# First mixer: three output projections as split fp32r products, with the weights rounded on ScalarE and their lower parts made on GpSimd

**Profile.** One profiled execution on the slowest core, in us unless ns is written; L12 is line 12 of the kernel. 1 busy time (PEld: TensorE's weight loads), 2 busy tenths in 40 slices (PEclk: granted clock), 3 DMA queues, 4 the chain that ended last, 5 costly groups with the idle time before them and its releaser, 6 DMA issues. The chain is left out here.

```text
span 2522.7 us, 34246 instructions
## 1 busy us (share of the span) xinstructions
PE 2373.0 (94%) x13937; PEld 1577.1 (63%) x13937; DVE 1142.7 (45%) x2374; ACT 674.9 (27%) x1213; POOL 22.5 (1%) x38
## 2 busy tenths in 40 slices
PE   8999999989999888888898879999999999999998
PEld 6786777874222222222222236889999999888887
DVE  5657973131111111111111116238887776788887
ACT  2125564020000000000000002324454444454444
POOL 1000000000000000000000000000000000000000
PEclk9999999989999999999989989899999999999999
DMA  5365556737999999999999991324775555777775
GB/s 172 107 217 172 177 171 203 242 140 300 405 428 428 428 428 427 428 427 428 428 428 428 428 369 35 133 84 140 222 228 175 179 174 178 249 241 243 242 242 162
DMA packets 205420, 677.03 MB, mean 268 GB/s; under 512 B 15072, under 2 KB 137200, under 8 KB 180336
## 3 DMA queue, kind: packets, MB, share of 16 engines
q1 hardware_dynamic: 205296, 675.30, 72.3%
HBM read 657.40 MB, written 17.83 MB: 268 GB/s over the span
## 5 line engine op out<-in xcount | busy, mean ns | idle before, releaser
L549 PE MATMUL ps<-u,ring 128*128 128x272 f32 x1248 | 298.7, 395 | 4.1 <-DVE ring L387 2.9
L984 PE MATMUL ps<-ring,tokens 128*34 128x512 f32 x1248 | 273.6, 593 | 16.6 <-DMA ring<-in_w_up 16.6
L549 PEld LDWEIGHTS ps<-u,ring 128*128 128x128 f32 x1248 | 233.1, 190 | 55.8 <-issue 8.7
L2019 PE MATMUL ps<-m_hi,row_hi 128*128 128x256 f32 x1024 | 256.4, 288 | 0.8 <-ACT peer_s L2085 0.8
L1162 DVE TENSOR_TENSOR first_room<-first_room,ps 98x512 f32<-98x512 f32 x32 | 21.8, 682 | 505.7 <-PE ps L984 505.7
L2019 PE MATMUL ps<-m_lo,row_hi 128*128 128x256 f32 x1024 | 250.7, 283 | 0.0
L984 PE MATMUL ps<-extra_early,tokens 128*34 128x512 f32 x752 | 197.4, 676 | 14.7 <-DMA extra_early<-in_w_gate 11.8
L984 PEld LDWEIGHTS ps<-ring,tokens 128*34 128x34 f32 x1248 | 72.2, 112 | 215.2 <-issue 185.5
L1001 PE MATMUL ps<-ring,first_room 128*34 128x512 f32 x768 | 179.6, 614 | 25.5 <-DVE first_room L1166 23.0
L2019 PEld LDWEIGHTS ps<-m_hi,row_hi 128*128 128x128 f32 x1024 | 195.7, 191 | 1.6 <-issue 1.0
L2019 PEld LDWEIGHTS ps<-m_lo,row_hi 128*128 128x128 f32 x1024 | 196.1, 191 | 0.0
(11 more groups left out here) (398 smaller groups left out, 3015.7 us busy)
## 6 DMA issues: line engine op xcount, KB each, us to landing
ring<-in_w_down SPq DMA_DIRECT2D x48, 2048.0 KB, 22.4
ring<-in_w_up SPq DMA_DIRECT2D x47, 2048.0 KB, 24.5
ring<-in_w_gate SPq DMA_DIRECT2D x31, 2048.0 KB, 24.7
extra_early<-in_w_gate SPq DMA_DIRECT2D x31, 2048.0 KB, 18.5
ring<-in_w_in SPq DMA_DIRECT2D x36, 1024.0 KB, 5.4
extra_early<-in_w_up SPq DMA_DIRECT2D x16, 2048.0 KB, 25.7
extra_early<-in_w_down SPq DMA_DIRECT2D x16, 2048.0 KB, 25.4
rows<-in_peer_u SPq DMA_DIRECT2D x64, 512.0 KB, 3.7
```

Source lines behind the costliest of these rows:

```text
L549: last = pe.matmul(bank[:, 0:T], wt[:, k, c:c + P], src[:, k, :], start=k == 0, stop=k == kt - 1)
L984: last = pe.matmul(s.ps[HALF * j:HALF * j + CAP, 2 * c + u % 2, :], s.tokens[:, 2 * (u // 2) + k, :], rows[k][:, 1024 * c + 512 * j:1024 * ...
L2019: pe.matmul(out, hi[:, P * k:P * k + P], m[:, k, :], start=k == 0 and m is s.m2_hi, stop=False)
```

**Timings so far.**

| | us |
|---|---|
| median of 3 runs (lowest, highest) | 2525.04 (2524.93, 2525.8) |
| profiled execution, its own time | 2524.76 |
| its span, first to last instruction | 2522.7 |
| TensorE busy | 2373.0 (94%) |
| VectorE busy | 1142.7 (45%) |
| ScalarE busy | 674.9 (27%) |
| GpSimd busy | 22.5 (1%) |

**Reference program.**

```python
c = jax.nn.silu(layer_norm(c, conf_ln_g[l], conf_ln_b[l]))
branch_conf = jnp.einsum('btc,cd->btd', c, w_conf_out[l])          # 1024 x 1024
...
y = bidir_ssd(xs, dt_raw, ssm_dt_bias[l], ssm_a_log[l], Bs, Cs, ssm_d[l]).reshape(b, Lt, SSM_INNER)
y = rms_norm(y * jax.nn.silu(z), w_ssm_norm[l])
branch_ssm = jnp.einsum('btc,cd->btd', y, w_ssm_out[l])            # 2048 x 1024
merged = gates[..., :D_MODEL] * branch_conf + gates[..., D_MODEL:] * branch_ssm
h = h + jnp.einsum('btd,de->bte', merged, w_out[l])                # 1024 x 1024
hn = rms_norm(h, w_norm_ffn[l])
h = h + expert_choice_ffn(hn, w_router[l], w_exp_gate[l], w_exp_up[l], w_exp_down[l])   # 16 experts
```

**Patch.** Each part of eight products (1024 x 128 weights) becomes three times eight fp32r products: upper weights x upper activations, upper weights x lower activations, lower weights x upper activations. ScalarE rounds the weights into one of two buffers (`w_hi`), GpSimd subtracts that from the weights in their own slot (`t1_lower`), ScalarE rounds the activations and VectorE makes their lower parts. The new tensors take room that is free by then, among it places into which expert blocks were fetched early: four of those blocks are now fetched later. `HALF_UNIT` and the order of the tiles stay as they are.

```diff
--- before.py
+++ after.py
@@ -103,9 +103,9 @@
 
         return self.add(w.rearrange("(k p) n -> p k n", p=P)[:, :, c0:c0 + n], kt, n)
 
-    def view(self, i):
+    def view(self, i, slots=None):
         src, a, b = self.units[i]
-        return self.slots[:, (i + self.first) % RING, 0:a * b].rearrange("p (a b) -> p a b", a=a)
+        return (self.slots if slots is None else slots)[:, (i + self.first) % RING, 0:a * b].rearrange("p (a b) -> p a b", a=a)
 
     def load(self, sp, i):
         if i >= RING:
...
@@ -251,6 +255,22 @@
     for k, unit in enumerate(ada):
         w.freed[unit] = (ada_done, k + 1)
     first_pair_tile = pos["z", 0]
+    parts, parts_of = [], {}
+    for t, (kind, _, unit, c) in enumerate(tiles):
+        if kind in ("conf", "ssm", "out"):
+            parts_of[t] = []
+            for k0 in range(0, IT if kind == "ssm" else KT, KT):
+                parts_of[t].append(len(parts))
+                parts.append((unit, k0, c))
+    def weights_of(n, slots=None):
+        unit, k0, c = parts[n]
+        return w.view(unit, slots)[:, k0:k0 + KT, c:c + P]
+    def upper_part(n):
+        return s.w_hi[:, n % 2, :].rearrange("p (k c) -> p k c", k=KT)
     square_rows = s.xbc[:, :, :].rearrange("p k t -> p (k t)")[:, 0:KT * T].rearrange("p (k t) -> p k t", k=KT)
     lngrid = s.cpad[:, :, 0:T]
     dt, a, cs = s.dt, s.a, s.cs
@@ -282,6 +302,9 @@
             pool.memset(s.cb[:, :, :], 0.0).then_inc(masks, 1)
             pool.wait_ge(cb_out, GROUPS)
             pool.memset(s.decay[:, :, :], 0.0).then_inc(clean, 1)
+            for n in range(len(parts)):
+                pool.wait_ge(w_hi, n + 1)
+                pool.tensor_tensor(weights_of(n, s.t1_lower), weights_of(n), upper_part(n).bitcast(F32), ALU.subtract).then_inc(w_lo, 1)
 
         @block.sync
         def _(sp):
@@ -289,7 +312,7 @@
             for q in range(2):
                 sp.dma_start(s.h[:, 4 * q:4 * q + 4, :], hT[:, 4 * q:4 * q + 4, :]).then_inc(h_in[q], 16)
             sp.dma_start(s.small[:, :], s.d["small"]).then_inc(small_in, 16)
-            before = {tiles[pos["ssm", m]][2]: m - 1 for m in range(1, 5)}
+            before = {tiles[pos["ssm", m]][2]: m + 1 for m in range(1, 3)}
             for i in range(len(w.units)):
                 w.load(sp, i)
                 if i == ada[-1] + RING:
@@ -300,21 +323,23 @@
                 if i in before:
 
                     sp.wait_ge(pair_done, PAIRS)
-                    sp.wait_ge(y_mid, IT)
                     s.load_expert_unit(sp, 0, AHEAD + before[i])
                 if i == tiles[pos["conf", 0]][2]:
                     sp.dma_start(s.w_router[:, :, :], s.d["w_router"].rearrange("(k p) e -> p k e", p=P)).then_inc(s.router_in, 16)
             sp.wait_ge(tiled, pos["ssm", KT - 1] + 1)
             for u in range(AHEAD - 1):
                 for part in range(2):
                     s.load_expert_unit(sp, 0, u, part)
             s.load_expert_unit(sp, 0, AHEAD - 1, 0)
+            s.load_expert_unit(sp, 0, AHEAD)
             sp.wait_ge(tiled, pos["out", 3] + 1)
             s.load_expert_unit(sp, 0, AHEAD + 4)
             sp.wait_ge(tiled, pos["out", 7] + 1)
+            s.load_expert_unit(sp, 0, AHEAD - 1, 1)
+            s.load_expert_unit(sp, 0, AHEAD + 1)
             s.load_expert_unit(sp, 0, AHEAD + 5)
-            s.load_expert_unit(sp, 0, AHEAD - 1, 1)
 
         @block.vector
         def _(dve):
@@ -379,6 +404,15 @@
                 dve.wait_ge(z_done, m + 1)
                 dve.wait_ge(y_out, m + 1)
                 dve.scalar_tensor_tensor(s.xbc[:, m, :], s.xbc[:, m, :], 0.5, s.zs[:, m, :], ALU.mult, ALU.mult).then_inc(y_mid, 1)
+            def lower_y(m):
+                dve.wait_ge(y_hi, m + 1)
+                dve.scalar_tensor_tensor(s.y_lo[:, m, :], s.xbc[:, m, :], s.col("ssm_norm")[:, m:m + 1],
+                                         s.y_hi[:, m, :].bitcast(F32), ALU.mult, ALU.subtract).then_inc(y_lo, 1)
+            def lower_m(m):
+                dve.wait_ge(m_hi, m + 1)
+                dve.tensor_tensor(s.u_lo[:, m, :], s.u[:, m, :], s.m_hi[:, m, :].bitcast(F32), ALU.subtract).then_inc(m_lo, 1)
 
             def gate_z(m):
 
@@ -484,12 +518,21 @@
                 dve.scalar_tensor_tensor(s.conf[:, k, :], s.conf[:, k, :], s.col("ln_g")[:, k:k + 1], s.std[:, :],
                                          ALU.mult, ALU.mult).then_inc(scaled, 1)
             store_ada(HALVES - 1)
+            for k in range(KT):
+                dve.wait_ge(c_hi, k + 1)
+                dve.tensor_tensor(s.conf_lo[:, k, :], s.conf[:, k, :], s.conf_hi[:, k, :].bitcast(F32), ALU.subtract)\
+                   .then_inc(c_lo, 1)
             for m in range(KT):
                 t = pos["conf", m]
                 if m == 0:
                     dve.wait_ge(gates_done, 1)
                 dve.wait_ge(tiled, t + 1)
                 dve.tensor_tensor(s.u[:, m, :], ps[:, t % 2, 0:T], s.gates[:, m, :], ALU.mult).then_inc(evac_d, 1)
+                if m >= 3:
+                    for i in range(3 * m - 9, min(3 * m - 6, 13)):
+                        lower_y(i)
+            for i in range(13, IT):
+                lower_y(i)
             dve.wait_ge(ystd, 1)
             link(dve.reciprocal(s.std[:, :], s.std[:, :]))
             dve.wait_ge(gates_done, 2)
@@ -502,6 +545,9 @@
                 dve.wait_ge(merged_step, m + 1)
                 dve.wait_ge(evac_d, KT)
                 dve.tensor_tensor(s.u[:, m, :], s.u[:, m, :], s.gates[:, KT + m, :], ALU.add).then_inc(evac_d, 1)
+                if m:
+                    lower_m(m - 1)
+            lower_m(KT - 1)
             wn = s.col("norm_ffn")
             dve.wait_ge(s.router_in, 16)
             dve.tensor_tensor(s.w_router[:, :, :], s.w_router[:, :, :], wn.unsqueeze(2).to_broadcast([P, KT, EXPERTS]),
@@ -536,17 +582,27 @@
                     src = s.conf if kind == "sum" else lngrid
                     for k in range(KT):
                         last = pe.matmul(bank[:, 0:T], s.ones[:, :], src[:, k, :], start=k == 0, stop=k == KT - 1)
+                elif t not in parts_of:
+                    for k in range(KT):
+                        last = pe.matmul(bank[:, 0:T], wt[:, k, c:c + P], s.u[:, k, :], start=k == 0, stop=k == KT - 1)
                 else:
-                    if kind == "conf":
-                        pe.wait_ge(silus, KT)
-                    elif kind == "ssm":
-                        pe.wait_ge(y_scaled, IT)
-                    elif kind == "out":
-                        pe.wait_ge(evac_d, 2 * KT)
-                    src = {"conf": s.conf, "ssm": s.xbc}.get(kind, s.u)
-                    kt = IT if kind == "ssm" else KT
-                    for k in range(kt):
-                        last = pe.matmul(bank[:, 0:T], wt[:, k, c:c + P], src[:, k, :], start=k == 0, stop=k == kt - 1)
+                    hi, hi_sem, lo, lo_sem = {"conf": (s.conf_hi, c_hi, s.conf_lo, c_lo), "ssm": (s.y_hi, y_hi, s.y_lo, y_lo),
+                                              "out": (s.m_hi, m_hi, s.u_lo, m_lo)}[kind]
+                    for n in parts_of[t]:
+                        k0 = parts[n][1]
+                        pe.wait_ge(w_hi, n + 1)
+                        for src, sem in ((hi, hi_sem), (lo, lo_sem)):
+                            for k in range(KT):
+                                if m == 0:
+                                    pe.wait_ge(sem, k0 + k + 1)
+                                last = pe.matmul(bank[:, 0:T], upper_part(n)[:, k, :], src[:, k0 + k, :],
+                                                 start=src is hi and k0 + k == 0, stop=False)
+                        last.then_inc(hi_used, 1)
+                        pe.wait_ge(w_lo, n + 1)
+                        for k in range(KT):
+                            last = pe.matmul(bank[:, 0:T], weights_of(n, s.t1_lower)[:, k, :], hi[:, k0 + k, :],
+                                             start=False, stop=n == parts_of[t][-1] and k == KT - 1)
                 last.then_inc(tiled, 1)
 
             def ada_products(k):
@@ -710,6 +766,13 @@
 
         @block.scalar
         def _(act):
+            def round_weights(n):
+                act.wait_ge(*w.ready[parts[n][0]])
+                if n >= 2:
+                    act.wait_ge(hi_used, n - 1)
+                    act.wait_ge(w_lo, n - 1)
+                act.activation(upper_part(n), weights_of(n), ACT.Copy).then_inc(w_hi, 1)
             def evacuate(t):
                 kind, m, _, _ = tiles[t]
                 act.wait_ge(tiled, t + 1)
@@ -767,9 +830,10 @@
                         act.wait_ge(y_sum, m - 3)
                     act.activation(s.sq[:, m % 4, :], s.xbc[:, m, :], ACT.Square).then_inc(squared, 1)
                 for m in ms:
                     act.wait_ge(squared, m + 1)
-                    act.activation(s.xbc[:, m, :], s.xbc[:, m, :], ACT.Copy, scale=s.col("ssm_norm")[:, m:m + 1])\
-                       .then_inc(y_scaled, 1)
```

(44 more changed lines are left out.)

**Forecast.** TensorE was taken to set the time around the change, and DMA at 428 GB/s in the expert stage behind it. Terms: 11 + 5.6 - 2.5 - 1 = 13 us; predicted 2511 us, range 2500 to 2524.

**Outcome.** New time over old: 0.9984, so close to no change.

| | before | after |
|---|---|---|
| median of 20 runs (lowest, highest), us | 2525.38 (2523.8, 2527.14) | 2521.22 (2519.73, 2523.01) |
| span of the profiled execution, us | 2522.7 | 2518.3 |
| second projection starts at | 437.23 | 440.91 |
| third projection starts at | 497.54 | 494.00 |
| routing starts at | 538.71 | 532.66 |

The ratio is 0.9984, 95% interval [0.9977, 0.999]: the kernel became 4.2 us faster, where 13 us had been summed up and 2511 us, 14 us less, forecast. The starts are those of the first matmul record of each stage; the first projection starts at 405.60 before and at 404.90 after. So the three stages took 31.6, 60.3 and 41.2 us before, and 36.0, 53.1 and 38.7 us after: the first became 4.4 us longer, the second 7.2 us shorter, the third 2.5 us shorter.

A forecast was written before the change was run, and what follows sets the result against it.

The forecast's parts named there:

- A part of 24 fp32r products takes 2.97 us instead of 3.7: Second and third projections: three times eight fp32r products replace eight fp32 ones, saving 11 us and 5.6 us.
- GpSimd stays hidden if its subtraction takes less than a part: GpSimd's lower weights: estimated at two to two and a half times a 0.95 us memset, under 2.97 us, so hidden.
- The way to a slower kernel was a GpSimd slowed by VectorE, to 4.2 us a part: Rival: sharing SBUF with VectorE, GpSimd's subtraction takes 4.2 us and paces 32 parts; kernel 2537 us; slower given 0.12.
- The first projection comes 2.5 us later: First projection: ScalarE's copies and roundings delay it about 5 us, 24 products a tile recover most; 2.5 us lost.
- The hand-overs cost 1 us: Between the projections: passing from one to the next was put at a loss of 1 us.
- The expert blocks loaded later cost nothing: Four expert blocks fetched later land in the stretch where TensorE routes tokens, at no cost.
- An earlier start of the expert stage moves the end by as much: Expert stage: DMA moves 428 GB/s with a fixed amount left to load, so an earlier start shortens the kernel equally.
- The sum of 13 us: Whole kernel: gains of 11 and 5.6 us in the second and third projections, less 2.5 and 1 us.

**Why the forecast had the right sign and a third of the size.**

The main cause: **GpSimd's 32 subtractions of 2.45 us stop VectorE wherever both inputs of its operation lie in SBUF.** Its operations of 272 columns with two such inputs went from 436 to 493 ns to 1283 to 1528 ns on average: one that began during a subtraction ended 0.3 us after it. Lower parts and evictions came late, TensorE stalled, and its clock fell behind the longest stall. With GpSimd's work cut to 8 columns a part, and nothing else but the stationary operand of the third products changed, the kernel took 2511.63 us: 10.0 us more gain than with it (9.6 us if the two medians are compared directly). The forecast of 2511 us for a measured 2521.22 us missed nearly that amount. In that run the three projections were 2.4 us longer, 11.9 us shorter and 3.4 us shorter than before the change, where 2.5 us longer, 11 us shorter and 5.6 us shorter less 1 us of hand-overs had been forecast; so one missing term makes up nearly the whole miss. The agreement in the first is partly luck, as the 2.4 us hold a fall of the clock that the forecast had not counted.

The Trainium skill, "SBUF — State Buffer", section "Who interferes with whom", states the mechanism: a VectorE instruction with two SBUF inputs takes its second one through a read port that it shares with GpSimd, and the page calls the shared pair "an exclusive lock". The traces agree: an operation that began 0.08 us after GpSimd's lasted until 0.3 us after its end (2.58 us for 0.49), an addition with one input in PSUM stayed at 441 ns, and the one of the same size with both in SBUF, at 1466 ns in the changed kernel, took 443 ns without GpSimd's work.

Point by point:

- *A part of 24 fp32r products takes 2.97 us instead of 3.7.* Right: 3.0 against 3.67 us. With GpSimd's work away the second projection took 48.4 instead of 60.3 us, 11.9 us less, and the forecast had 11. The product term carries the change; in the kernel as it is, the second projection gave 7.2 and the third 2.5 us, against 11 and 5.6 forecast.
- *GpSimd stays hidden if its subtraction takes less than a part.* This is the step that failed: the forecast put the cost of GpSimd's work at nothing. The duration was nearly right, 2.45 us where 1.9 to 2.4 us had been estimated, TensorE hardly ever waited for a lower weight (0.1 us in all), and the conclusion that it costs nothing was still wrong: an engine that is fast enough for its own consumer can slow another one. Its cost was asked for on the engine that does the work, and it fell on the neighbour.
- *The way to a slower kernel was a GpSimd slowed by VectorE, to 4.2 us a part.* The collision was named, but with the loser exchanged: GpSimd all but kept its pace (2.36 to 2.70 us each) and VectorE waited. The real price was 10 us, without GpSimd being late itself. The 2537 us that the forecast gave for this case does not come out of its terms either: 32 parts at 4.2 us for 3.7 us are 16 us more than before, 2541 us.
- *The first projection comes 2.5 us later.* It came 4.4 us later. The pacing by ScalarE was seen (one product per 0.87 us for the last six of the first eight), the clock was not: the granted clock fell to 0.50 while TensorE idled between products, and the 16 products after it took from 410.67 to 414.29 us, 3.6 us instead of 2.0. With the eight copies left out the clock stayed at 1.00 and the whole kernel gained 4.0 us. With GpSimd's work cut away instead, this stage was 1.9 us shorter. The wait for the sum of squares, which the forecast named, was there and cost 0.9 us.
- *The hand-overs cost 1 us.* Those into the second and third projection cost more. In the second, TensorE stalled for 1.4 us and lost 2.5 us more behind that: its next 28 products took 6.0 us (447.10 to 453.10 us) where 0.125 us each would make 3.5 us. About 0.9 us of these went with the first four products, which waited one by one for VectorE's last lower parts, and the rest by the lower clock. At the start of the third it waited 1.7 us, of which 0.9 us was for VectorE's lower part; the kernel before waits 1.1 us there.
- *The expert blocks loaded later cost nothing.* The traces bear this out: from the first product of the experts to the last with their weights it is 905.9 us before and 906.0 us after, and TensorE has no wait on a DMA between the third projection and the experts.
- *An earlier start of the expert stage moves the end by as much.* It holds from the experts' first product on, which came 4.9 us earlier while the span became 4.4 us shorter. It does not hold from the start of the routing, which came 6.05 us earlier: 1.2 us were lost between there and that first product (30.1 us instead of 28.9 us). 0.8 us of that lies at its start, where the clock stayed at its lower level for longer (12 products took 2.23 us instead of 1.53 us). Without GpSimd's work this loss did not occur: the routing began 12.8 us earlier for a span 13.0 us shorter, and with ScalarE's copies left out as well 15.8 us earlier for 16.2 us. Why the clock behaved so was not tried.
- *The sum of 13 us.* Taken off the 2525.04 us of the kernel before it gives 2512 us, and the last line said 2511 us; against a miss of 10 us this does not matter.

With the first projection put back to fp32 and the other two left split, the kernel took 2513.46 us with the full result. So the split of that projection, where ScalarE has the SiLUs, the gates and the squares to do in the same stretch, cost about 8 us more than it gave: 4.6 us in its own stage and 3.8 us in the next, where VectorE's lower parts came late by GpSimd's work on its weights.

**What to carry to other kernels.**

Before work goes to an idle GpSimd, list what VectorE does in the same stretch: each operation with two SBUF inputs can be stopped for a whole GpSimd instruction (2.5 to 2.7 us for 0.49 us here), while those with one input in PSUM ran on at 441 ns. Ask what a piece of work does to its neighbours, and not only whether it is ready in time. Cost a split product (three fp32r for one fp32) by its set-up as well as by its products: here 0.67 us a part could be earned 32 times, 21 us in all, and 4.2 us were left of it; most of the rest was spent on feeding it, above all in the first projection, whose inputs come last. There TensorE, fed one product at a time, lost twice, once while it waited and once more at the lower clock behind it (16 products in 3.6 us instead of 2.0).

**What the runs showed of the hardware.**

- GpSimd's subtraction of 128 x 1024 elements, two SBUF inputs, took 2449 ns; VectorE's of the same shape takes 1223 ns in the second block, half of that. The Trainium skill, "GPSIMD Engine Reference", section "Elementwise — side-by-side cycle accounting", has 1.96 for that ratio, of an addition of 2048 columns, and the trace shows 2.00.
- In the records a blocked VectorE operation shows as a long one, not as idle time: 1283 to 1528 ns on average for 436 to 493 ns of work. The page of the profile then says that VectorE is busier, not that it waits. The sign is that one shape has two durations, depending on where its inputs lie.
- The collision is one of whole instructions, and the one that began first went first. All 19 VectorE operations of 272 columns with two SBUF inputs that began during a subtraction of GpSimd ended 0.3 us after it, however much of it was left. The other way round, nine of the 32 subtractions began 0.33 to 0.45 us before the end of such a VectorE operation, and they took 2.56 to 2.70 us, the others 2.36 to 2.43 us. A VectorE addition with one input in PSUM that lay wholly inside a subtraction kept its 441 to 442 ns.

```profile
433.30 0.49 DVE L410 SCALAR_TENSOR_TENSOR xbc_parts<-xbc,small,ring_parts 128x272 fp32r<-128x272 f32 x1
433.34 2.70 POOL L307 TENSOR_TENSOR ring_parts<-ring,ring_parts 128x1024 fp32r<-128x1024 f32 x1 [0.61 <-ACT ring_parts L774]
```

- The stall of 1.4 us was followed by about 3.4 us at the lower clock (the windows show 0.50 for 2 us and 0.66 for 2 more). A wait of 0.75 and one of 0.91 us at the start of the third projection were followed by the lower clock in the run with the first projection in fp32 (eight products in 1.8 us) and not in the changed kernel (1.0 us), so the same waits can cost 1.5 us or nothing.
